# Expert activations with the prompt tokens stationary, and expert gates as one split one-hot product of 256 columns a token

## The chip, the core and the metric

The kernel runs on one core of a Trainium2 chip. A core has TensorE (matrix products into the PSUM memory), VectorE, ScalarE, GpSimd (called POOL in the rows) and SyncE, which only issues transfers; they run side by side and wait for each other through semaphores. The metric is the device time of one execution in microseconds (us); lower is better.

## The reference, cut to what matters

Two layers of a trunk; after each one's mixer comes a layer of product-key experts, the part that changes. 128 prompt tokens and 512 sample tokens go through it.

```python
q = (xb @ w_q).reshape(PEER_BLOCK, H_P, 2, D_HALF)          # 8 heads, two halves
s = jnp.einsum('thcd,hcnd->thcn', q, sub_keys)              # 128 keys a half
sv, si = lax.top_k(s, TOPK)                                 # 16 best of each half
...
best, pos = lax.top_k(cand, TOPK)                           # 16 best of 256 pairs
idx = jnp.take_along_axis(cand_idx, pos, axis=-1)           # expert = 128 * i + j
g = jax.nn.softmax(best, axis=-1)
act = jax.nn.gelu(jnp.einsum('thkd,td->thk', u_tab[idx], xb), approximate=False)
return jnp.einsum('thk,thkd->td', (g * act), v_tab[idx])
```

There are 128 x 128 = 16384 experts, each with a row of 1024 in `u_tab` and in `v_tab`; a token uses 8 x 16 = 128 of them.

## The kernel before, in words

The kernel computes the activations of all experts for all tokens as dense products, in blocks of 128 experts (one j, all 128 i), and for the 512 sample tokens also the dense gate matrix and the dense value product. For the 128 prompt tokens it gathers the chosen activations and the chosen rows of `v_tab` with indirect transfers issued by POOL (L1742, L1750), and VectorE adds them up (L1183).

Precision: a float32 factor is split into a high part (ScalarE, `wH`, L1480) and a low part (POOL, `wL`, L1731), and a product is three one-pass matmuls in the type f32r: high by high, high by low, low by high (`split_products`, L550 to L554). Matmuls of plain float32 data show as two records each.

Activation blocks: a pair of blocks shares one 128 x 2048 slice of the expert table. `act_block(b)` (L589) multiplies the block's 128 experts, stationary, with the 640 tokens, moving, as two halves of 320 columns: 8 x 2 x 3 = 48 matmuls. ScalarE takes the gelu out of PSUM (L1518) and stores each pair to DRAM (L1521). Two PSUM buffers alternate between even and odd blocks.

Gates: in blocks 48 to 111 (`B0` = 48, `NGRP` = 64 groups of 8 sample tokens) each activation block is followed by one group of the gate product (`build`, L598). For a token the gate matrix over (i, j) is a product of two one-hot matrices over its 128 choices: VectorE makes the one for i (L1148) and the one for j (L1149), and multiplies the latter by the gate weights (L1150); TensorE multiplies the two in plain float32, 128 columns a token, 8 tokens a group (L603). ScalarE copies the group from PSUM banks 4 and 5 into `gst` (L1531), in the order [i, token], so that neighbouring columns lie 64 bytes apart; every second group is stored (L1535). VectorE's one-hot matrices have two buffers, the PSUM result one.

The order on every engine is that of the program text; each waits on semaphore counts (`hot_ready`, `g_evac`, `act_gelu`, `products`). After block 127 follow the value products (L624 to L638): 64 slices of 48 matmuls of 512 columns.

Of the kernel before, what the change touches and what calls it, by code (L numbers as in the profile page):

```python
# [63 lines left out]
def trunk(nc, a, o, upto):  # L64
# [39 lines left out]
    Ad = nc.dram_tensor("expert_acts", [NBLK, P, JB, T], f32, kind="Internal").ap()  # L104
    Gd = nc.dram_tensor("expert_gates", [NBLK, P, DEC // 16, JB, 16], f32, kind="Internal").ap()
    vrows = a["v"].rearrange("l m p (b d) -> (l m p b) d", b=2)
    acts = Ad.rearrange("b p j (t o) -> (b p j t) o", o=1)
# [90 lines left out]
    abuf = sb("abuf", [P, 2, 2, T], scope=pu)  # L198
# [17 lines left out]
    sb("cs_pad", [P, 124 * KB], scope=cs)  # L216
# [4 lines left out]
    jbits = sb("jbits", [P, 5, HK], u32, scope=cs)  # L221
    jf = sb("jf", [P, 5, HK], scope=cs)
    cs.close()
    hs_ = ExitStack()
    sb("hk_pad", [P, 114 * KB], scope=hs_)
    hkT = sb("hkT", [P, 2, DEC], scope=hs_)
    hs_.close()
# [8 lines left out]
    hots_ = wide[:, 4096:8192].rearrange("p (s c t n) -> p s c t n", s=2, c=2, t=8)  # L236
    eq = PS[:, 4:6, :].rearrange("p b (a n) -> p (b a) n", n=TOPK)
    gT = PS[:, 6, :]
# [7 lines left out]
    sb("v_pad", [P, 82 * KB], scope=pv)  # L246
    WL0 = sb("WL0", [P, JV, DEC], f32r, scope=pv)
    acc0 = sb("acc0", [P, D], scope=pv)
    ubuf = sb("ubuf", [P, NGAT, D], scope=pv)
# [6 lines left out]
    rowsP = [ubuf[:, 0, :], ubuf[:, 1, :], gate_rows[:, 0, :], gate_rows[:, 1, :]]  # L256
# [36 lines left out]
    rows_moved = sem("rows_moved")  # L293
# [48 lines left out]
    with ctx, nc.Block() as block:  # L342
# [3 lines left out]
        def _(pe):  # L346
# [219 lines left out]
            def peer(l):  # L566
# [22 lines left out]
                def act_block(b):  # L589
# [6 lines left out]
                    done(feature_major_split(slot, b % 2, b % 2), ("a", l, b))  # L596

                def build(q):  # L598
                    pe.wait_ge(hot_ready, l * NGRP + q + 1)
                    if q:  # L600
                        pe.wait_ge(g_evac, l * NGRP + q)
                    for tk in range(8):
                        last = nc.tensor.matmul(PS[:, 4 + tk // 4, (tk % 4) * P:(tk % 4 + 1) * P], hots_[:, q % 2, 0, tk, :],  # L603
                                                hots_[:, q % 2, 1, tk, :], start=True, stop=True)
                    done(last, ("g", l, q))

                for b in range(N_KEYS):
                    if b == B0:
                        for t in range(1, NT):
# [4 lines left out]
                            for c in range(2):  # L614
                                nc.tensor.transpose(PS[:, 4 + t % 2, c * P:(c + 1) * P], hkt[:, t, c, :], ident[:])
# [3 lines left out]
                    if B0 <= b < B0 + NGRP:  # L619
                        build(b - B0)  # L620
# [183 lines left out]
        def _(ve):  # L804
# [243 lines left out]
            def peer(l):  # L1048
# [32 lines left out]
                for t in range(NT):  # L1081
# [27 lines left out]
                    if t == 0:  # L1109
                        for c in range(2):  # L1110
                            do(V.tensor_copy(jbits[:, c, :], hk[:, c, :]))
# [878 lines left out]
```

## Time and profile before

| | us |
|---|---|
| device time, median of 3 runs | 5550.69 (5548.08 to 5553.17) |
| profiled execution, its device time | 5550.09 |
| profiled execution, its span in the trace | 5548.3 |
| TensorE busy | 5266.7 |
| VectorE busy | 2759.8 |
| ScalarE busy | 1406.8 |

The span is the time from the first to the last instruction of the profiled execution; the device time lies 1.8 us above it. Busy times of engines overlap. A row of a timeline gives the start in us from the span's start and the duration. Matmuls are pipelined: one shows longer than the distance to the next one's start, and throughput is read from starts.

### The profile page before, as it was taken

What the parts mean: (1) busy time and instruction counts of PE and PEld (TensorE: products, weight loads), DVE (VectorE), ACT (ScalarE), POOL (GpSimd) and SP (SyncE); (2) the same over time, 40 slices, a digit from 0 to 9 for tenths busy, and PEclk for the clock granted to TensorE, in tenths of its full rate; (3) what the DMA queues carried; (4) which work ended last, traced back from release to release, by engine and by line L of the source; (5) the groups of instructions that cost most, each with busy time, mean ns of one, the idle gap of its engine ahead of it and who ended that gap; (6) DMA issues with size and microseconds to landing.
All of it is one profiled execution on the core that took longest, in us unless ns stands there. A gap on an engine that the chain in (4) does not pass through costs nothing.

```text
span 5548.3 us, 70231 instructions
## 1 busy us (share of the span) xinstructions
PE 5266.7 (95%) x30167; PEld 4632.0 (83%) x30167; DVE 2759.8 (50%) x4805; ACT 1406.8 (25%) x1508; POOL 1477.2 (27%) x831
## 2 busy tenths in 40 slices
PE   8999879999999999999799999989999999999997
PEld 3587768999999978888666668979999999878886
DVE  1135358943434136666555551279724432166666
ACT  0111011223444322222222222022234443222222
POOL 0001212332222255552111110023332222465531
PEclk9987989999999999999799999999999999999998
DMA  8410011333444468888200011022334444588883
GB/s 314 172 50 27 12 69 54 119 117 137 156 156 159 142 228 308 304 300 298 107 35 31 31 50 54 19 73 102 124 127 157 155 156 156 196 304 298 296 295 137
DMA packets 295242, 835.85 MB, mean 151 GB/s; under 512 B 23912, under 2 KB 157288, under 8 KB 242704
## 3 DMA queue, kind: packets, MB, share of 16 engines
q1 hardware_dynamic: 91680, 520.91, 25.6%
q10 hardware_dynamic: 158196, 176.07, 9.2%
q0 software_dynamic: 45056, 134.38, 7.1%
q8 instruction: 238, 3.90, 0.3%
q14 instruction: 72, 0.59, 0.0%
HBM read 674.40 MB, written 156.80 MB: 150 GB/s over the span
## 4 chain that ended last, share of the span: by engine, by line
PE 90%; DVE 5%; POOL 2%; ACT 1%; issue 1%; DMA 1%; ACTq 0%; DVEq 0%
PE PS L552 20%; PE PS L554 20%; PE PS L553 20%; PE PS L603 4%; PE PS L674 3%; PE PS L380 3%; PE PS L424 3%; PE PS L787 3%; PE PS L765 3%; PE PS L459 2%; PE PS L749 2%; POOL A L1742 1%; PE PS L544 1%; DVE EP L1296 1%; PE PS L671 1%
## 5 line engine op out<-in xcount | busy, mean ns | idle before, releaser
L552 PE MATMUL PS<-hH,wH 128*128 128x320 f32 x4608 | 1439.9, 312 | 29.5 <-DVE hL L1064 28.5
L553 PE MATMUL PS<-hL,wH 128*128 128x320 f32 x4608 | 1425.7, 309 | 0.0
L554 PE MATMUL PS<-hH,wL 128*128 128x320 f32 x4608 | 1425.6, 309 | 0.0
L1731 POOL TENSOR_TENSOR wL<-raw,wH 128x2048 fp32r<-128x2048 f32 x144 | 668.6, 4643 | 1661.4 <-ACT wH L1480 1661.4
L552 PEld LDWEIGHTS PS<-hH,wH 128*128 128x128 f32 x4608 | 867.7, 188 | 30.7 <-issue 29.2
L553 PEld LDWEIGHTS PS<-hL,wH 128*128 128x128 f32 x4608 | 867.8, 188 | 0.0
L554 PEld LDWEIGHTS PS<-hH,wL 128*128 128x128 f32 x4608 | 866.9, 188 | 0.0
L554 PE MATMUL PS<-wH,WL 128*128 128x512 f32 x2048 | 803.9, 393 | 0.0
L1480 ACT ACTIVATE wH<-raw 128x2048 fp32r<-128x2048 f32 x272 | 520.4, 1914 | 1110.3 <-PE PS L554 1039.7
L1171 DVE TENSOR_TENSOR wL<-raw,wH 128x2048 fp32r<-128x2048 f32 x128 | 293.3, 2292 | 467.0 <-ACT wH L1480 467.0
L1750 POOL DMA_INDIRECT ubuf<-in_v,idxV x256 | 354.8, 1386 | 579.6 <-DVE acc L1183 535.4
L1148 DVE TENSOR_TENSOR wide<-PS,hkT 128x1024 f32<-128x1024 f32 x128 | 156.7, 1225 | 640.5 <-PE PS L603 640.4
L1518 ACT ACTIVATE abuf<-PS 128x640 f32<-128x640 f32 x256 | 180.4, 705 | 1150.4 <-PE PS L554 1150.4
L554 PEld LDWEIGHTS PS<-wH,WL 128*128 128x128 f32 x2048 | 386.7, 189 | 86.5
L552 PE MATMUL PS<-wH,wideR 128*128 128x512 f32 x1024 | 408.1, 399 | 27.5 <-DVE wL L1171 25.9
L553 PE MATMUL PS<-wL,wideR 128*128 128x512 f32 x1024 | 405.9, 396 | 0.0
L553 PE MATMUL PS<-wL,WH 128*128 128x512 f32 x1024 | 398.5, 389 | 0.0
L552 PE MATMUL PS<-wH,WH 128*128 128x512 f32 x1024 | 398.3, 389 | 0.0
L1183 DVE SCALAR_TENSOR_TENSOR acc<-ubuf,A,acc 128x1024 f32<-128x1024 f32 x254 | 325.6, 1282 | 40.0 <-DMA ubuf<-in_v,idxV 26.9
L1742 POOL DMA_INDIRECT A<-expert_acts,idxA x256 | 296.6, 1159 | 143.1 <-issue 77.4
L1531 ACT ACTIVATE wide<-PS 128x1024 f32<-128x1024 f32 x128 | 253.0, 1977 | 138.2 <-PE PS L603 138.2
L552 PEld LDWEIGHTS PS<-wH,wideR 128*128 128x128 f32 x1024 | 194.9, 190 | 73.4 <-DVE wL L1171 27.6
(322 smaller groups left out, 6719.3 us busy)
## 6 DMA issues: line engine op xcount, KB each, us to landing
raw<-in_u SPq DMA_DIRECT2D x128, 1024.0 KB, 4.8
raw<-in_v SPq DMA_DIRECT2D x128, 1024.0 KB, 4.9
expert_acts<-abuf ACTq DMA_DIRECT2D x128, 640.0 KB, 3.0
expert_gates<-wide ACTq DMA_DIRECT2D x64, 1024.0 KB, 5.1
wide<-expert_acts SPq DMA_DIRECT2D x64, 1024.0 KB, 5.7
ring<-in_w_mod SPq DMA_DIRECT2D x48, 1024.0 KB, 6.2
wide<-expert_gates SPq DMA_DIRECT2D x16, 2048.0 KB, 11.9
gb<-expert_gates SPq DMA_DIRECT2D x16, 2048.0 KB, 12.0
```

The costliest lines, as they stand in the source:

```text
L552: nc.tensor.matmul(out, lhsH, rhsH, start=start, stop=False)
L553: nc.tensor.matmul(out, lhsH, rhsL, start=False, stop=False)
L554: return nc.tensor.matmul(out, lhsL, rhsH, start=False, stop=stop)
L603: last = nc.tensor.matmul(PS[:, 4 + tk // 4, (tk % 4) * P:(tk % 4 + 1) * P], hots_[:, q % 2, 0, tk, :], hots_[:, q % 2, 1, tk, :], start=T ...
L1171: V.tensor_tensor(wL[:, n % NSPLIT, :], raw[:, n % NRAW, :], wH[:, n % NSPLIT, :].bitcast(f32), ALU.subtract).then_inc(lo_v, 1)
L1183: V.scalar_tensor_tensor(acc0[:], ubuf[:, k % NGAT, :], A0[:, k:k + 1], acc0[:], ALU.mult, ALU.add).then_inc(acc_done, 1)
L1480: S.activation(wH[:, n % NSPLIT, :], raw[:, n % NRAW, :], ACT.Copy).then_inc(hi_ready, 1)
L1518: S.activation(abuf[:, pr % 2, half, :].rearrange("p (a t) -> p a t", a=2), PS[:, 2 * half:2 * half + 2, 0:HT], ACT.Gelu).then_inc(act_gel ...
L1531: S.activation(gst[:, s, :, (q % 2) * 8:(q % 2 + 1) * 8].rearrange("p i t -> p t i"), PS[:, 4:6, :].rearrange("p b (t i) -> p (b t) i", i= ...
L1731: G.tensor_tensor(wL[:, n % NSPLIT, :], raw[:, n % NRAW, :], wH[:, n % NSPLIT, :].bitcast(f32), ALU.subtract).then_inc(lo_u, 1)
L1742: G.indirect_dma_start(A0[:, k:k + 1], None, in_=acts, in_offset=bass.IndirectOffsetOnAxis(ap=idxA[:, k:k + 1], axis=0)).then_inc(a0_full[ ...
L1750: G.indirect_dma_start(ubuf[:, k % NGAT, :], None, in_=vrows, in_offset=bass.IndirectOffsetOnAxis(ap=idxV[:, k:k + 1], axis=0)).then_inc(g ...
```

## The change

Activations: the moving operand of a block's 8 x 3 matmuls is now the 512 sample tokens alone, in one PSUM bank (0 or 1). After every odd block the 128 prompt tokens are the stationary operand of 24 matmuls, and the pair's 256 experts the moving one (bank 2). Their gelu goes to `abuf0`, which is stored every four pairs into a DRAM tensor of its own, [token, expert]; the index arithmetic of the gathers becomes shorter.

Gates: VectorE splits the gate weights into a high and a low part, and makes for each token one f32r matrix of 256 columns, the j one-hot matrix times the high part and times the low part. One one-pass matmul of 256 columns a token gives both partial results. A group is built in two halves of four tokens, one in the middle of the activation block and one behind it, both into banks 3 and 4. ScalarE copies the high result into `gst`, and VectorE then adds the low result to it in place.

```diff
-                def build(q):
-                    pe.wait_ge(hot_ready, l * NGRP + q + 1)
-                    if q:
-                        pe.wait_ge(g_evac, l * NGRP + q)
-                    for tk in range(8):
-                        last = nc.tensor.matmul(PS[:, 4 + tk // 4, (tk % 4) * P:(tk % 4 + 1) * P], hots_[:, q % 2, 0, tk, :],
-                                                hots_[:, q % 2, 1, tk, :], start=True, stop=True)
-                    done(last, ("g", l, q))
+                    for half in range(2):
+                        for k in range(4 * half, 4 * half + 4):
+                            w = slice(k * SLICE + (b % 2) * P, k * SLICE + (b % 2 + 1) * P)
+                            last = split_products(PS[:, b % 2, :], wH[:, slot, w], wL[:, slot, w], hH[:, k, P:T], hL[:, k, P:T],
+                                                  k == 0, k == KD - 1)
+                        if half == 0 and build_group is not None:
+                            build(build_group, 0)
+                    done(last, ("a", l, b))
+                    if b % 2 == 1:
+                        if l * 64 + b // 2 >= 1:
+                            pe.wait_ge(act0_gelu, l * 64 + b // 2)
+                        for k in range(KD):
+                            w = slice(k * SLICE, (k + 1) * SLICE)
+                            last = split_products(PS[:, 2, 0:SLICE], hH[:, k, 0:P], hL[:, k, 0:P], wH[:, slot, w], wL[:, slot, w],
+                                                  k == 0, k == KD - 1)
+                        done(last, ("a0", l, b // 2))
+                    if build_group is not None:
+                        build(build_group, 1)
+
+                def build(q, c):
+                    if c == 0:
+                        pe.wait_ge(hot_ready, l * NGRP + q + 1)
+                    if q or c:
+                        pe.wait_ge(g_evac, 2 * (l * NGRP + q) + c)
+                    for tk in range(4):
+                        last = nc.tensor.matmul(PS[:, 3 + tk // 2, (tk % 2) * 2 * P:(tk % 2 + 1) * 2 * P].rearrange("p (c j) -> p c j", c=2),
+                                                hots_[:, q % 2, 0, 4 * c + tk, :], hots_[:, q % 2, 1:3, 4 * c + tk, :], start=True, stop=True)
+                    done(last, ("g", l, q, c))
...
+                link(V.tensor_copy(gH[:], gP[:, 0, :]))
+                link(V.tensor_tensor(gP[:, 1, :], gP[:, 0, :], gH[:].bitcast(f32), ALU.subtract))
+                link(V.tensor_copy(gP[:, 0, :], gH[:].bitcast(f32)))
...
-                    link(V.tensor_tensor(hots_[:, q % 2, 1], io, bc(hkT[:, 1, ts], N_KEYS), ALU.is_equal))
-                    V.tensor_tensor(hots_[:, q % 2, 1], hots_[:, q % 2, 1], bc(gT[:, ts], N_KEYS), ALU.mult).then_inc(hot_ready, 1)
-
-                for q in range(NGRP):
-                    hots(q)
+                    link(V.tensor_tensor(hots_[:, q % 2, 2], io, bc(hkT[:, 1, ts], N_KEYS), ALU.is_equal))
+                    one = hots_[:, q % 2, 2].bitcast(f32)
+                    link(V.tensor_tensor(hots_[:, q % 2, 1], one, bc(gP[:, 0, ts], N_KEYS), ALU.mult))
+                    V.tensor_tensor(hots_[:, q % 2, 2], one, bc(gP[:, 1, ts], N_KEYS), ALU.mult).then_inc(hot_ready, 1)
+
+                def gates_out(q, c):
+                    ve.wait_ge(g_high, 2 * (l * NGRP + q) + c + 1)
+                    first = (q % 2) * 8 + 4 * c
+                    out = gst[:, q // 2 % 2, :, first:first + 4].rearrange("p i t -> p t i")
+                    V.tensor_tensor(out, out, gates_[:, 1], ALU.add).then_inc(g_evac, 1)
+
+                for q in range(NGRP + 2):
+                    if q >= 2:
+                        gates_out(q - 2, 0)
+                        gates_out(q - 2, 1)
+                    if q < NGRP:
+                        hots(q)
...
+                def gate_half(q, c):
+                    s, first = q // 2 % 2, (q % 2) * 8 + 4 * c
+                    act.wait_ge(products, at["g", l, q, c])
+                    if q % 2 == 0 and c == 0 and l * 32 + q // 2 >= 2:
+                        act.wait_ge(g_stored[s], 16 * (l * 16 + q // 4))
+                    S.activation(gst[:, s, :, first:first + 4].rearrange("p i t -> p t i"), gates_[:, 0], ACT.Copy).then_inc(g_high, 1)
```

On VectorE, in the middle of the gate groups, the order before was this (line, operation, output and inputs, elements, and the semaphores waited for):

```order
L1148 TENSOR_TENSOR wide<-PS,hkT 128x1024 [waits products]
L1149 TENSOR_TENSOR wide<-PS,hkT 128x1024
L1150 TENSOR_TENSOR wide<-wide,PS 128x1024 [waits vec_chain]
L1148 TENSOR_TENSOR wide<-PS,hkT 128x1024 [waits products]
L1149 TENSOR_TENSOR wide<-PS,hkT 128x1024
```

and it is now this, at the same place (`wideR` holds the one-hot matrices, `wide` the gate block `gst`):

```order
L1177 TENSOR_TENSOR wide<-wide,PS 128x4x128 [waits g_high] x2
L1167 TENSOR_TENSOR wideR<-PS,hkT 128x1024 [waits products]
L1168 TENSOR_TENSOR wideR<-PS,hkT 128x1024
L1170 TENSOR_TENSOR wideR<-wideR,PS 128x1024 [waits vec_chain]
L1171 TENSOR_TENSOR wideR<-wideR,PS 128x1024 [waits vec_chain]
L1177 TENSOR_TENSOR wide<-wide,PS 128x4x128 [waits g_high] x2
L1167 TENSOR_TENSOR wideR<-PS,hkT 128x1024 [waits products]
```

A fourth one-hot operation (L1171) has come in, and between two groups stand the two adds of the group two before, each behind a wait for ScalarE's copy (`g_high`).

On TensorE, around the end of an odd block, a whole group used to stand behind the block:

```order
L554 MATMUL PS<-hH,wL 128x320
L603 MATMUL PS<-wide 128x128 [waits g_evac,hot_ready]
L603 MATMUL PS<-wide 128x128 x7
L552 MATMUL PS<-hH,wH 128x320 [waits act_gelu,lo_u]
L553 MATMUL PS<-hL,wH 128x320
```

and now half a group stands in the block's middle, the prompt matmuls behind the block, and the other half behind those:

```order
L561 MATMUL PS<-hH,wL 128x512
L628 MATMUL PS<-wideR 128x256 [waits g_evac,hot_ready]
L628 MATMUL PS<-wideR 128x256 x3
L559 MATMUL PS<-hH,wH 128x512
...
L561 MATMUL PS<-hH,wL 128x512
L559 MATMUL PS<-wH,hH 128x256 [waits act0_gelu]
L560 MATMUL PS<-wL,hH 128x256
...
L561 MATMUL PS<-wH,hL 128x256
L628 MATMUL PS<-wideR 128x256 [waits g_evac]
L628 MATMUL PS<-wideR 128x256 x3
L559 MATMUL PS<-hH,wH 128x512 [waits act_gelu,lo_u]
```

So TensorE now waits twice in a block for the gate block to be cleared (`g_evac`), which VectorE's add signals, where it waited once for ScalarE's copy.

On ScalarE the copy of a group (L1531, behind the gelu of its block) has become two copies of half the size (L1547), one ahead of the gelu and one behind the prompt gelu (L1570):

```order
L1511 ACTIVATE wH<-raw 128x2048 [waits products,raw_full1]
L1547 ACTIVATE wide<-PS 128x4x128 [waits g_stored,products]
L1559 ACTIVATE abuf<-PS 128x512 [waits a_stored,products]
L1547 ACTIVATE wide<-PS 128x4x128 [waits products] x2
L1559 ACTIVATE abuf<-PS 128x512 [waits products]
L1562 DMA expert_acts<-abuf 128x1024 [waits act_gelu]
L1570 ACTIVATE abuf<-PS 128x256 [waits a0_stored0,products]
L1547 ACTIVATE wide<-PS 128x4x128 [waits products]
L1579 DMA expert_gates<-wide 128x16x128 [waits g_evac]
```

The store of the gates (L1579) now waits for VectorE's add.

## Rows read from the trace of the kernel before

**Rows 1.** Page, part 1: engine, busy us, share of the span, instructions.

```profile
PE 5266.7 (95%) x30167; PEld 4632.0 (83%) x30167; DVE 2759.8 (50%) x4805; ACT 1406.8 (25%) x1508; POOL 1477.2 (27%) x831
```

**Rows 2.** Page, part 4: shares of the chain that ended last, by engine.

```profile
PE 90%; DVE 5%; POOL 2%; ACT 1%; issue 1%; DMA 1%; ACTq 0%; DVEq 0%
```

**Rows 3.** Windows: length, busy us of PE, PEld, DVE, ACT, POOL, clock, DMA, GB/s.

```profile
1500.00:1600.00 100.00, 100.00 (x726) 100.00 (x725) 39.78 (x34) 40.99 (x28) 24.53 (x6) 1.00 0.48 160
1870.00:1980.00 110.00, 110.00 (x756) 110.00 (x755) 4.30 (x2) 29.63 (x25) 32.53 (x7) 1.00 0.46 170
```

**Rows 4.** Waits: who waited for whom, us in total, times, longest.

```profile
DVE wide L1148 <- PE PS L603: 640.4, 124, 5.2
DVE ssum L1128 <- ACT wide L1524: 238.1, 2, 119.1
```

**Rows 5.** Timeline of ScalarE in plain blocks: start, duration, instruction, idle before.

```profile
1939.74 0.70 ACT L1518 ACTIVATE abuf<-PS 128x640 f32<-128x640 f32 x1 [3.96 <-PE PS L554]
...
1953.82 0.70 ACT L1518 ACTIVATE abuf<-PS 128x640 f32<-128x640 f32 x1 [3.96 <-PE PS L554]
```

**Rows 6.** Timeline of ScalarE among the value products.

```profile
2030.37 1.92 ACT L1480 ACTIVATE wH<-raw 128x2048 fp32r<-128x2048 f32 x1 [7.17 <-PE PS L554]
2041.26 1.92 ACT L1480 ACTIVATE wH<-raw 128x2048 fp32r<-128x2048 f32 x1 [8.97 <-PE PS L554]
```

**Rows 7.** Groups by form: busy us, mean ns of one, idle before, releaser.

```profile
L1531 ACT ACTIVATE wide<-PS 128x1024 f32<-128x1024 f32 x128 | 253.0, 1977 | 138.2 <-PE PS L603 138.2
...
L459 PE MATMUL PS<-ring,hT 128*128 128x256 f32 x640 | 138.5, 379 | 0.0
...
L1599 ACT ACTIVATE cpad<-PS 128x512 f32<-128x512 f32 x24 | 14.2, 591 | 0.0
...
L1306 DVE TENSOR_TENSOR wide<-wide,PS 128x512 f32<-128x512 f32 x20 | 13.8, 688 | 48.0 <-PE PS L749 48.0
...
L1598 ACT ACTIVATE cpad<-PS 128x128 f32<-128x128 f32 x24 | 6.7, 278 | 133.3 <-PE PS L674 133.3
```

**Rows 8.** Timeline of VectorE over one gate group.

```profile
1514.49 1.22 DVE L1148 TENSOR_TENSOR wide<-PS,hkT 128x1024 f32<-128x1024 f32 x1 [5.21 <-PE PS L603]
1515.63 1.21 DVE L1149 TENSOR_TENSOR wide<-PS,hkT 128x1024 f32<-128x1024 f32 x1
1516.88 1.22 DVE L1150 TENSOR_TENSOR wide<-wide,PS 128x1024 f32<-128x1024 f32 x1
1523.32 1.23 DVE L1148 TENSOR_TENSOR wide<-PS,hkT 128x1024 f32<-128x1024 f32 x1 [5.22 <-PE PS L603]
```

**Rows 9.** Timeline of TensorE around one gate product.

```profile
1512.36 0.31 PE L554 MATMUL PS<-hH,wL 128*128 128x320 f32 x1
1512.51 1.95 PE L603 MATMUL PS<-wide 128*128 128x128 f32 x16
1514.21 0.40 PE L552 MATMUL PS<-hH,wH 128*128 128x320 f32 x1
```

**Rows 10.** Timelines of ScalarE and VectorE: a hand-off.

```profile
2001.10 1.91 ACT L1480 ACTIVATE wH<-raw 128x2048 fp32r<-128x2048 f32 x1 [11.38 <-DMA expert_acts<-abuf]
...
2003.04 2.31 DVE L1171 TENSOR_TENSOR wL<-raw,wH 128x2048 fp32r<-128x2048 f32 x1 [18.35 <-ACT wH L1480]
```

**Rows 11.** Timeline of POOL behind the last activation block.

```profile
2001.56 1.17 POOL L1742 DMA_INDIRECT A<-expert_acts,idxA  x1 [32.89 <-PE PS L554]
```

**Rows 12.** Page, part 6: issues, KB each, median us to landing.

```profile
expert_acts<-abuf ACTq DMA_DIRECT2D x128, 640.0 KB, 3.0
```

**Rows 13.** Timeline of TensorE, two waits, and windows (PEclk) behind them.

```profile
223.47 0.51 PE L424 MATMUL PS<-hT,ring 128*128 128x320 f32 x1 [2.59 <-DVE hT L835]
...
223.50:226.00 2.50, 2.50 (x10) 1.00 0.97 227
...
2898.11 1.14 PE L749 MATMUL PS<-xs,EP 128*128 128x64 f32 x6 [3.01 <-DVE EP L1296]
...
2900.00:2904.00 4.00, 4.00 (x21) 0.50 0.00 0
```

More of the change, by code:

```diff
@@ L103, in trunk @@
     gdram = nc.dram_tensor("gate_rows", [DEPTH, 2, 2, D], f32, kind="Internal").ap()
-    Ad = nc.dram_tensor("expert_acts", [NBLK, P, JB, T], f32, kind="Internal").ap()
+    A0d = nc.dram_tensor("prompt_acts", [P, N_KEYS * N_KEYS], f32, kind="Internal").ap()
+    Ad = nc.dram_tensor("expert_acts", [NBLK, P, JB, DEC], f32, kind="Internal").ap()
     Gd = nc.dram_tensor("expert_gates", [NBLK, P, DEC // 16, JB, 16], f32, kind="Internal").ap()
     vrows = a["v"].rearrange("l m p (b d) -> (l m p b) d", b=2)
-    acts = Ad.rearrange("b p j (t o) -> (b p j t) o", o=1)
+    acts = A0d.rearrange("t (e o) -> (t e) o", o=1)
     mx = ExitStack()
@@ L215, in trunk @@
     cs = ExitStack()
[L216 removed]
+    sb("cs_pad", [P, 130 * KB], scope=cs)
     pos = sb("pos", [P, H_P, TOPK], u32, scope=cs)
@@ L245, in trunk @@
     WL1 = sb("WL1", [P, JV, DEC], f32r, scope=pv)
-    sb("v_pad", [P, 82 * KB], scope=pv)
+    sb("v_pad", [P, 80 * KB], scope=pv)
+    acc0 = sb("acc0", [P, D], scope=pv)
+    ubuf0 = sb("ubuf0", [P, D], scope=pv)
     WL0 = sb("WL0", [P, JV, DEC], f32r, scope=pv)
-    acc0 = sb("acc0", [P, D], scope=pv)
-    ubuf = sb("ubuf", [P, NGAT, D], scope=pv)
+    ubuf1 = sb("ubuf1", [P, NGAT - 1, D], scope=pv)
+    ubuf = [ubuf0[:]] + [ubuf1[:, i, :] for i in range(NGAT - 1)]
     pv.close()
@@ L1517, in peer @@
                         act.wait_ge(a_stored[pr % 2], 16 * (l * 32 + pr // 2))
-                    S.activation(abuf[:, pr % 2, half, :].rearrange("p (a t) -> p a t", a=2), PS[:, 2 * half:2 * half + 2, 0:HT], ACT.Gelu).then_inc(act_gelu, 1)
+                    S.activation(abuf[:, pr % 2, half, :], PS[:, half, :], ACT.Gelu).then_inc(act_gelu, 1)
                     if half == 1:
@@ L1737, in peer @@
                     pool.wait_ge(a_stored[half], 16 * 32 * (l + 1))
-                pool.wait_ge(products, at["a", l, N_KEYS - 1])
+                    pool.wait_ge(a0_stored[half], 16 * 8 * (l + 1))
+                pool.wait_ge(products, at["a0", l, 63])
                 pool.wait_ge(hot_ready, NGRP * (l + 1))
@@ L1841, in act_load @@
                         else:
-                            sp.wait_ge(products, at["g", l, NGRP - 1])
+                            sp.wait_ge(products, at["g", l, NGRP - 1, 1])
                             for half in range(2):
@@ L1854, in gate_load @@
                         elif b == 1:
-                            sp.wait_ge(products, at["a", l, N_KEYS - 1])
+                            sp.wait_ge(products, at["a0", l, 63])
                         else:
```

100 lines of the change are left out of this document (50 added, 50 removed).

## The prediction

> **What bounds the kernel now.** I read the page's first part, then the chain of waits, then windows and timelines of the expert stage. TensorE is busy for 95% of the span and VectorE for 50% [rows 1], and TensorE holds 90% of the chain that ended last [rows 2]. In the windows, one in the middle of the gate products and one in plain activation blocks, TensorE is busy for the whole window at clock 1.00 [rows 3]: there only TensorE's own work counts, and everybody else has room. VectorE waited for TensorE 124 times between two gate groups, up to 5.2 us each [rows 4]. So before the change a block's length is the sum of its matmuls. The question is whether that is still so after it.
>
> **Plain blocks (64 of the 128 in a layer).** Two gelus two blocks apart start 14.08 us apart, so 96 matmuls of 320 columns take 146.7 ns each [rows 5]. In the value products 48 matmuls of 512 columns lie between two high parts, 10.89 us, 226.9 ns each [rows 6]. Both are one pass. The line through the two has 0.418 ns a column and a fixed part of 13 ns; at 256 columns it gives 120 ns. A pair of blocks becomes 48 x 0.2269 + 24 x 0.120 = 13.77 us. The column count is the same (96 x 320 = 48 x 512 + 24 x 256); what goes is the fixed part of 24 matmuls, 0.31 us a pair. 32 plain pairs in each of 2 layers: **-20 us**. The Trainium skill, "TensorE: Matmul & The Clock Gate", section "Back-to-back issue gap", gives a fixed part of 2.5 ns, by which this term would be only 24 x 2.5 ns x 64 = -4 us; the rows of this kernel, with a weight load before every matmul, show 13 ns, and I take them.
>
> No row has a one-pass matmul of 256 columns. Below, 256 columns at the line, 120 ns; above, the f32 matmul, whose 256 columns take two records of 216 ns (138.5 us over 640 records) [rows 7]: 432 ns. I take the line, because 320 and 512 lie on it with a sensible slope; the upper end is a rival.
>
> **Gate blocks, TensorE alone.** A group now takes 8.83 us, from L1148 at 1514.49 to L1148 at 1523.32 [rows 8], of which the gate product holds 1.70 us (8 matmuls of two records) [rows 9]. After: an even block is 24 x 0.2269 + 8 x 0.120 = 6.41 us, an odd one has the 24 prompt matmuls too, 9.29 us. Were TensorE all, a pair would fall from 17.66 to 15.70 us, 64 pairs would give -125 us, and the kernel would end at 5550 - 20 - 125 = 5405.
>
> **Gate blocks, the loop through ScalarE and VectorE.** Both halves of a group write the same banks 3 and 4, so each half needs the half before it cleared away, by ScalarE's copy and then VectorE's add. VectorE runs in order: add (q,0), add (q,1), then the four one-hot operations of group q+2, then add (q+1,0). TensorE can't start half 1 of group q+1 before that last add, and add (q,1) can't start before half 1 of group q was copied. So once a block, from one half 1 to the next, this chain must be walked:
> - end of the half's product to ScalarE's start: 0.20 us (the last 320-column matmul starts at 1512.36 and its 0.31 us end at 1512.67; 0.147 us of that pass before the next one starts) [rows 9].
> - ScalarE's copy of 512 columns into places 64 bytes apart. The 1024-column copy of this kind takes 1977 ns, while 512 and 128 contiguous columns take 591 and 278 [rows 7]: fixed 0.17 us, 0.82 to 0.83 ns a column contiguous, 1.76 ns strided. Hence 0.17 + 512 x 1.76 = 1.07 us.
> - the add, d. Next start 0.08 us before its end, as L1148 is followed after 1.14 of 1.22 us [rows 8].
> - four one-hot operations: 1.14 + 1.25 + 1.25 + 1.13 = 4.77 us, from the spacing of the three of now, of which one waits for its forerunner and in future two do [rows 8].
> - the add of the next half, d, and its product, 4 x 0.120 = 0.48 us.
> - two hand-offs of 0.03 us (ScalarE's operation ends at 2003.01, VectorE starts at 2003.04) [rows 10].
>
> Together 6.50 + 2d. Even with d = 0 this is longer than the even block's 6.41 us, so the -125 us can't be had: **in even blocks VectorE, not TensorE, sets the pace**, and in odd ones from d = 1.4 on.
>
> **What d is.** No row of VectorE steps through SBUF by 64 bytes. From below: 512 contiguous columns with one PSUM operand, 688 ns [rows 7], fixed 0.155 and 1.04 ns a column. From above: reading and writing each pay ScalarE's factor 1.76/0.83 = 2.12, one after the other: 0.155 + 2 x 512 x 2.21 = 2.4 us. Between: ScalarE's own 1.76 ns a column, 1.06 us; its factor on VectorE's column time, 1.29 us. I take the middle of these two, 1.18 us, since the strided copy is the only row of this access. The Trainium skill, "Advanced Engine Details and Errata", section "SBUF Cachelines", says that accesses that each touch another 16-byte line pay a penalty; it gives no price, but by it 0.69 us would be out. The trace agrees for ScalarE's write (1977 ns against the 1020 that contiguous columns would take); for VectorE no run here shows it yet.
>
> With d = 1.18 the loop takes 8.86 us. A pair is 8.86 + 9.29 = 18.15 us against 17.66, +0.49 x 64 = **+31 us**. TensorE then waits 2.45 us in each even block.
>
> **Start of the gates.** After the last hkT copy VectorE has three new operations of 512 columns (3 x 0.69) and one more one-hot operation before the first group is ready, about 7.0 us, and TensorE now has half a block, 2.7 us, to cover it, not a whole one: 4.3 us twice, **+9 us**.
>
> **Costed at nothing.** The shorter index arithmetic: VectorE sits idle 119 us afterwards in each layer, waiting for the exponentials [rows 4]. Smaller gelus and fewer copied columns: ScalarE idles 3.96 us before each of the gelus shown [rows 5]. End of the activations: in the first layer POOL's gathers start at 2001.56 [rows 11], behind the landing of the last store; this now is a store of 512 KB issued at the same distance, with the same 2 MB gate load ahead of it. If it lands in the 3 us of a usual store instead [rows 12], some 8 us a layer are won: 0 taken, -16 kept for the range. Stores and loads move fewer bytes.
>
> **Sum.** -20 + 31 + 9 = +20 us on the profiled execution's 5550.1 us (span 5548.3), which is 0.6 us from the median 5550.7: **5570 us**. About 0.2%, 11 us, can be told from no change.
>
> **Rivals.**
> - *The add runs at the contiguous rate* (the other side). d = 0.69: loop 7.88, pair 17.17, -31 instead of +31: 5508. Before and after are equal at a pair of 17.83, a loop of 8.54, d = 1.02: that is the point from which it decides. For it: only contiguous VectorE rows exist, all at one column a cycle. Against it: ScalarE's stride.
> - *The add pays for reading and writing.* d = 2.4: loop 11.3, both blocks bound, pair 22.6: +317 instead of +31, near 5855; half way, d = 1.7, loop 9.9: +137, 5675.
> - *The clock falls at the recurring waits.* A wait of 2.59 us left it at 1.00, one of 3.01 us after sparse work was followed by 0.50 [rows 13]. If it fell for 3.5 us in each even block: +1.75 x 64 = +112, 5680. Against it: before and behind these waits TensorE is dense, as at 223 us.
> - *256 one-pass columns cost 432 ns*: +0.312 x 24 x 128 = +960 us in the prompt products alone, above 6500.
> - *TensorE alone decides*: 5405; excluded above by the loop with d = 0, unless the one-hot operations got shorter, for which no row speaks.
>
> **How the numbers follow.** Forecast (d from 0.93 to 1.4): 0.50, own range 5540 to 5600. Contiguous add or nearly (d below 0.93), together with an earlier landing: 0.27. Dear add 0.10, clock 0.10, slow 256 columns 0.02, TensorE alone 0.01. Within 0.2% lies d from 0.93 to 1.11, 0.21 taken from the forecast; slower is the rest of it, 0.29, with the three dear cases, 0.22: 0.51; faster 0.28. The range holds the contiguous case and half the dear ones: 5500 to 5690.
>
> **What would show it.** VectorE's add in the profile after: its duration is d; below 1.0 the sign turns. TensorE waiting once in two gate blocks, before the second half's product, released by the add, 2 to 3 us each, some 64 times; no wait in odd blocks. Plain pairs 13.77 us apart, prompt matmuls 120 ns apart. Clock 1.00 through the gate blocks. Wrong would make it: waits elsewhere, an add far from 1.18 us, or a landing of the last prompt store that moves the gathers.

## The result, and the profile after

The changed kernel takes 5613.6 us (median of 4 runs, 5613.2 to 5614.0) against 5550.3 us (5548.1 to 5553.2): ratio 1.0115, 95% interval 1.0103 to 1.0128. It is **slower by 1.1%**, 63 us. The forecast was 5570 us, with a chance of 0.51 for slower; the time lies 43 us above it, inside the stated range of 5500 to 5690 and outside the forecast's own 5540 to 5600.

Page of the changed kernel, part 1 and the first line of part 4 (answers to [rows 1] and [rows 2]):

```profile
PE 5193.8 (93%) x26071; PEld 4272.5 (76%) x26071; DVE 3175.5 (57%) x5183; ACT 1436.5 (26%) x1764; POOL 1474.3 (26%) x831
...
PE 81%; DVE 13%; ACT 2%; POOL 1%; issue 1%; DMA 1%; ACTq 0%; DVEq 0%
```

TensorE is busy for 73 us less and the kernel takes 63 us more. The chain says who took over: VectorE holds 13% of it instead of 5%, TensorE 81% instead of 90%.

Waits and groups by form: VectorE's add (L1177), ScalarE's copy of a half (L1547), and TensorE's gate product (L628).

```profile
PE PS L628 <- DVE wide L1177: 128.0, 64, 2.2
...
L1177 DVE TENSOR_TENSOR wide<-wide,PS 128x512 f32<-128x512 f32 x256 | 273.0, 1066 | 347.7 <-ACT wide L1547 347.7
L1547 ACT ACTIVATE wide<-PS 128x512 f32<-128x512 f32 x256 | 271.3, 1060 | 355.6 <-PE PS L628 351.4
L628 PE MATMUL PS<-wideR 128*128 128x256 f32 x1024 | 171.4, 289 | 136.1 <-DVE wide L1177 128.0 <-DVE wideR L1171 8.1
```

The first row is the forecast's wait, released by the add: 62 of the 64 recur once in two blocks with 2.0 to 2.2 us each, the other two, of 0.65 and 0.92 us, stand at the two starts of the gates. The add takes 1.07 us, ScalarE's copy 1.06; both gate starts together cost TensorE 8.1 us of waiting for one-hot matrices (last row). Now the timeline of TensorE's gate products over a pair and a half (even block's second half first; in brackets the wait), and windows over the stage of the gates and from the second half of an even block to the next product, twice (clock is the third number from the end; [rows 3] shows it before):

```profile
1503.81 0.74 PE L628 MATMUL PS<-wideR 128*128 128x256 f32 x4 [2.00 <-DVE wide L1177]
1508.72 0.64 PE L628 MATMUL PS<-wideR 128*128 128x256 f32 x4
1514.84 0.63 PE L628 MATMUL PS<-wideR 128*128 128x256 f32 x4
1518.05 0.63 PE L628 MATMUL PS<-wideR 128*128 128x256 f32 x4
1523.41 0.74 PE L628 MATMUL PS<-wideR 128*128 128x256 f32 x4 [1.99 <-DVE wide L1177]
1526.77 0.63 PE L628 MATMUL PS<-wideR 128*128 128x256 f32 x4
...
1314.00:1914.00 600.00, 536.09 (x2792) 453.66 (x2791) 421.87 (x376) 240.64 (x253) 141.92 (x31) 0.95 0.43 143
1503.80:1508.70 4.90, 4.89 (x16) 4.00 (x17) 3.00 (x3) 1.08 (x1) 1.33 (x1) 0.65 0.53 171
1523.40:1526.80 3.40, 3.39 (x17) 2.87 (x18) 1.52 (x2) 1.06 (x1) 1.34 (x1) 1.00 0.19 48
```

Two stretches with the same 16 matmuls behind the same wait of 2.0 us: one took 4.91 us with a mean granted clock of 0.65 (between the two levels, 1.2 and 2.4 GHz), the other 3.36 us at 1.00. The distances behind the 62 recurring waits fall into these two kinds: 34 of 4.86 to 4.94 us, 28 of 3.30 to 3.36. So 34 pairs lose 1.6 us each to the clock, 54 us in all. A pair without a fall takes 17.98 us, or 18.3 in every fourth pair, where the issue of the prompt store stands ahead of ScalarE's copy (forecast: 18.15); one with a fall takes 19.6 or 19.9.

ScalarE in the plain blocks ([rows 5] before) and at both ends of the first layer's gates:

```profile
1314.68 0.60 ACT L1559 ACTIVATE abuf<-PS 128x512 f32<-128x512 f32 x1 [3.09 <-PE PS L561]
...
1919.47 0.60 ACT L1559 ACTIVATE abuf<-PS 128x512 f32<-128x512 f32 x1 [0.56 <-PE PS L561]
1924.91 0.60 ACT L1559 ACTIVATE abuf<-PS 128x512 f32<-128x512 f32 x1 [4.84 <-PE PS L561]
1938.69 0.60 ACT L1559 ACTIVATE abuf<-PS 128x512 f32<-128x512 f32 x1 [4.84 <-PE PS L561]
```

Plain pairs stand 13.78 us apart (forecast 13.77). Between the first two rows lie 32 pairs of gate blocks: 604.8 us, 18.90 us a pair on average, falls included.

### The profile page after: what moved, and what is told of

Read it like the earlier page. It is cut to its first block, busy times and chain, and to the rows that moved or that the text cites. A ratio compares the mean times of both kernels' runs of the same rounds, so it can differ in the third digit from the quotient of the medians.

```text
span 5612.1 us, 62735 instructions
## 1 busy us (share of the span) xinstructions
PE 5193.8 (93%) x26071; PEld 4272.5 (76%) x26071; DVE 3175.5 (57%) x5183; ACT 1436.5 (26%) x1764; POOL 1474.3 (26%) x831
## 4 chain that ended last, share of the span: by engine, by line
PE 81%; DVE 13%; ACT 2%; POOL 1%; issue 1%; DMA 1%; ACTq 0%; DVEq 0%
PE PS L559 18%; PE PS L560 18%; PE PS L561 18%; PE PS L698 3%; PE PS L387 3%; PE PS L431 3%; PE PS L811 3%; PE PS L789 2%; PE PS L466 2%; DVE wide L1177 2%; PE PS L628 2%; PE PS L773 2%; DVE wideR L1170 1%; DVE wideR L1171 1%; POOL A L1787 1%
## 5 line engine op out<-in xcount | busy, mean ns | idle before, releaser
L559 PE MATMUL PS<-hH,wH 128*128 128x512 f32 (+1 forms) x2560 | 985.1, 385 | 29.5 <-DVE hL L1088 28.4
L560 PE MATMUL PS<-hL,wH 128*128 128x512 f32 (+1 forms) x2560 | 982.1, 384 | 0.0
L561 PE MATMUL PS<-hH,wL 128*128 128x512 f32 (+1 forms) x2560 | 980.7, 383 | 0.0
L559 PEld LDWEIGHTS PS<-hH,wH 128*128 128x128 f32 x2560 | 496.1, 194 | 105.1 <-issue 29.2
L561 PEld LDWEIGHTS PS<-hH,wL 128*128 128x128 f32 x2560 | 496.2, 194 | 87.5
L560 PEld LDWEIGHTS PS<-hL,wH 128*128 128x128 f32 x2560 | 496.1, 194 | 74.0
L1177 DVE TENSOR_TENSOR wide<-wide,PS 128x512 f32<-128x512 f32 x256 | 273.0, 1066 | 347.7 <-ACT wide L1547 347.7
L1547 ACT ACTIVATE wide<-PS 128x512 f32<-128x512 f32 x256 | 271.3, 1060 | 355.6 <-PE PS L628 351.4
L1787 POOL DMA_INDIRECT A<-prompt_acts,idxA x256 | 292.2, 1141 | 143.2 <-issue 77.4
L628 PE MATMUL PS<-wideR 128*128 128x256 f32 x1024 | 171.4, 289 | 136.1 <-DVE wide L1177 128.0
```

Of the source, the lines that this page charges most:

```text
L559: nc.tensor.matmul(out, lhsH, rhsH, start=start, stop=False)
L560: nc.tensor.matmul(out, lhsH, rhsL, start=False, stop=False)
L561: return nc.tensor.matmul(out, lhsL, rhsH, start=False, stop=stop)
L628: last = nc.tensor.matmul(PS[:, 3 + tk // 2, (tk % 2) * 2 * P:(tk % 2 + 1) * 2 * P].rearrange("p (c j) -> p c j", c=2), hots_[:, q % 2, 0, ...
L1177: V.tensor_tensor(out, out, gates_[:, 1], ALU.add).then_inc(g_evac, 1)
L1547: S.activation(gst[:, s, :, first:first + 4].rearrange("p i t -> p t i"), gates_[:, 0], ACT.Copy).then_inc(g_high, 1)
```

## Theory and rivals

Theory: the loop copy, add, four one-hot operations, add makes TensorE wait in even blocks, as forecast, and on top of it the clock falls behind about half of these waits; the rest of the change is sound. Rivals: the clock costs nothing, since VectorE sets the pace anyway; the new products or strided operations are slow by themselves; one of the two parts of the change is bad alone.

## The experiments

The kernel before took 5548.8 to 5549.0 us beside these runs; ratios are to it.

### The wait filled, and half filled

```diff
                     if build_group is not None:
+                        if b % 2 == 0:
+                            pe.wait_ge(act_gelu, gb_)
+                            for _ in range(8):
+                                nc.tensor.matmul(PS[:, 1, :], wH[:, slot, 0:P], hH[:, 0, P:T], start=True, stop=True)
                         build(build_group, 1)
```

> The changed kernel with 8 extra matmuls of 512 columns (1.81 us) in each even gate block, ahead of the second half's gate product; they write the other, free activation bank, and their result is overwritten. The loop through ScalarE and VectorE stays as it is, TensorE merely works through the 2.0 us in which it waited. Theory (18 or so of 32 pairs a layer lose 1.6 us to the lower clock that follows the wait): the clock holds at 1.00, a pair takes 17.9 to 18.1 us throughout, and the time is 5550 to 5560 us. Rival (the time is lost in the waits of the loop themselves, and the clock costs nothing where VectorE sets the pace): 5608 to 5620. Second rival (the lower clock comes from the sum of work, not from the wait): it falls as often, 5610 or more.

5567.0 us, ratio 1.0032 (1.0020 to 1.0045): 47 us less than the changed kernel, by giving TensorE more work. Window over the gates, and two gelus 32 pairs apart, 578.6 us or 18.08 us a pair:

```profile
1314.00:1880.00 566.00, 557.33 (x2994) 473.83 (x2993) 422.32 (x376) 237.67 (x250) 141.94 (x31) 1.00 0.45 149
...
1316.98 0.60 ACT L1563 ACTIVATE abuf<-PS 128x512 f32<-128x512 f32 x1 [2.85 <-PE PS L561]
...
1895.60 0.60 ACT L1563 ACTIVATE abuf<-PS 128x512 f32<-128x512 f32 x1 [0.56 <-PE PS L561]
```

The clock holds, and the pair is as long as one without a fall in the changed kernel, so 47 of the 63 us come from the clock behind the waits; the loop by itself leaves a pair at 18.08 us against 17.66 before. Both rivals are out: the clock does cost time, and with more work it no longer falls behind these waits. The time missed the expected 5550 to 5560 by 7 us, since 18.08 is the upper end of the expected 17.9 to 18.1, and the expected time went with the lower.

The same with 4 matmuls:

> The changed kernel with 4 extra matmuls of 512 columns (0.91 us) in each even gate block, where the run with 8 filled the whole wait: a wait of about 1.1 us is left, and the pair stays at 18.0 us. Theory (it is the length of the wait after which the clock falls: behind 2.0 us in 34 of 64 pairs, behind 1.6 us in 11, behind 0.8 us in none): hardly any pair shows the lower clock, 5560 to 5575 us. Rival (any wait of TensorE in this rhythm of 18 us brings it): it falls in as many pairs, and 1.6 us of it are lost in each, 5595 to 5615.

5560.8 us, ratio 1.0022 (1.0013 to 1.0031). TensorE's waits, and the window:

```profile
PE PS L632 <- DVE wide L1181: 69.8, 62, 1.3
...
1314.00:1880.00 566.00, 530.54 (x2877) 452.10 (x2878) 422.70 (x378) 238.58 (x250) 142.07 (x31) 1.00 0.46 151
```

A wait of 1.1 us is left in each pair, and no fall. It is the wait's size that matters here, not that there is one. (Of the 11 falls that the expectation counts behind waits of 1.6 us, in the run with contiguous adds below, two stand at the start of the gates; the other 9 stand behind waits of 1.9 us, and none behind one of 1.6.)

### VectorE's add moved in among the one-hot operations

```diff
                 def hots(q):
                     if q >= 2:
+                        gates_out(q - 2, 1)
                         ve.wait_ge(products, at["g", l, q - 2, 1])
...
+                    if q >= 1:
+                        gates_out(q - 1, 0)
                     one = hots_[:, q % 2, 2].bitcast(f32)
...
-                for q in range(NGRP + 2):
-                    if q >= 2:
-                        gates_out(q - 2, 0)
-                        gates_out(q - 2, 1)
-                    if q < NGRP:
-                        hots(q)
+                for q in range(NGRP):
+                    hots(q)
+                gates_out(NGRP - 2, 1)
+                gates_out(NGRP - 1, 0)
+                gates_out(NGRP - 1, 1)
```

> The changed kernel with VectorE's order alone altered: the add of half 0 of a group now stands between the second and the third one-hot operation of the next group, not behind all four; the same operations, the same number. Theory (the chain copy, add, four one-hot operations, add sets the pace of the even blocks, and the clock falls because TensorE waits there): the loop no longer holds the four operations, VectorE needs about 7.0 us a block and TensorE 6.41 and 9.29, so a pair takes 15.7 to 16.2 us instead of the mean 18.82, TensorE waits less than 0.3 us in any block, the granted clock is 1.00 through the gate blocks, and the time is 5414 to 5445 us. Rival (something else in the new blocks slows TensorE: the 256-column gate products, or the strided traffic of copy and add): the pair stays above 17.5 us and the time above 5530.

5500.8 us, ratio 0.9911 (0.9895 to 0.9928): 113 us less than the changed kernel with the same operations on every engine, the clock at 1.00, but 56 us above the end of the expected range. TensorE's waits, then ScalarE around one of them:

```profile
PE PS L628 <- DVE wide L1180: 53.0, 62, 1.2
...
1517.01 0.38 ACTq L1581 DMA_DIRECT2D expert_gates<-wide  x1
1517.49 1.92 ACT L1513 ACTIVATE wH<-raw 128x2048 fp32r<-128x2048 f32 x1 [1.63 <-DVE wide L1180]
1519.31 1.04 ACT L1549 ACTIVATE wide<-PS 128x512 f32<-128x512 f32 x1
```

Neither theory said that: the wait shrank from 2.0 to 0.85 us, and has another cause. ScalarE stood 1.63 us before the gate store, which needs the last add, then did a high part, and copied the half only at 1519.31, though its product had started at 1517.12. In the changed kernel such a copy ends at 1501.46 and the add, behind the one-hot operations, starts only at 1502.73, so ScalarE's delay was hidden. So ScalarE's order was changed as well, on top of this kernel (`store_gates` is the old wait and gate store, taken out of its place behind the second copy):

```diff
...
-                    if half == 0:
-                        high(8 + pr + 1)
                     q = b - B0
                     if 0 <= q < NGRP:
                         gate_half(q, 0)
+                    if half == 0:
+                        if 2 <= q <= NGRP:
+                            store_gates(q - 1)
+                        high(8 + pr + 1)
...
```

> The kernel with VectorE's add moved in among the one-hot operations, and ScalarE's order altered as well: at the start of an even block the copy of the half's product comes first, then the gate store of the pair before and the high part of the next weights; before, the copy stood behind both. Theory (the wait of 0.8 us that was left in even blocks after the add was moved is ScalarE's: its copy starts at 1519.31, 1.7 us after the product, because a store's wait of 1.63 us and a high part of 1.92 us stand ahead of it): the wait goes, a pair falls from 17.03 to 15.8 to 16.0 us, which is TensorE's own work, and the time from 5500.8 to 5422 to 5440 us. Rival (VectorE, with 7.0 us of operations in an even block of 6.4 us, sets the pace there): a wait of 0.5 to 0.8 us stays, 5470 to 5500.

5433.0 us, ratio 0.9792 (0.9779 to 0.9806), as the theory had it. Timeline of the gate products, from the second half of an odd block to the next one's:

```profile
1515.91 0.63 PE L628 MATMUL PS<-wideR 128*128 128x256 f32 x4
1519.13 0.63 PE L628 MATMUL PS<-wideR 128*128 128x256 f32 x4
1522.33 0.64 PE L628 MATMUL PS<-wideR 128*128 128x256 f32 x4
1525.69 0.71 PE L628 MATMUL PS<-wideR 128*128 128x256 f32 x4
1531.85 0.63 PE L628 MATMUL PS<-wideR 128*128 128x256 f32 x4
```

No wait is left on three of four products, and a pair takes 15.94 us. The one from 1522.33 to 1525.69 is 0.15 us longer than the others, and its add ends only at 1525.55: VectorE's six operations of a group stand without a gap from 1518.64 to 1525.46, 6.8 us, in an even block of 6.4.

### The prompt product split over both blocks

```diff
-                    if b % 2 == 1:
-                        if l * 64 + b // 2 >= 1:
-                            pe.wait_ge(act0_gelu, l * 64 + b // 2)
-                        for k in range(KD):
+                    if b % 2 == 0 and l * 64 + b // 2 >= 1:
+                        pe.wait_ge(act0_gelu, l * 64 + b // 2)
+                    for k in range(4 * (b % 2), 4 * (b % 2) + 4):
...
+                    if b % 2 == 1:
                         done(last, ("a0", l, b // 2))
```

> The changed kernel with the 24 prompt matmuls of a pair split, 12 in the even and 12 in the odd block; nothing else moves. Both blocks then hold 7.85 us of TensorE's work against a loop of 8.63. Theory (the loop sets the pace of even blocks only because the prompt product stands in the odd ones): TensorE waits about 0.8 us in every block instead of 2.0 in every second one, a pair takes 17.3 us; with the clock at 1.00 that is 64 x (18.82 - 17.26) = 100 us less, 5514. If the shorter waits let the clock fall as often as now, 5570. Rival (the loop isn't what TensorE waits for): no change, 5613.

5523.5 us, ratio 0.9954 (0.9937 to 0.9970). Waits, two of them in the timeline, and the window:

```profile
PE PS L628 <- DVE wide L1177: 73.4, 124, 0.6
...
1501.47 0.74 PE L628 MATMUL PS<-wideR 128*128 128x256 f32 x4 [0.58 <-DVE wide L1177]
1504.79 0.63 PE L628 MATMUL PS<-wideR 128*128 128x256 f32 x4
1510.17 0.74 PE L628 MATMUL PS<-wideR 128*128 128x256 f32 x4 [0.58 <-DVE wide L1177]
...
1314.00:1840.00 526.00, 491.17 (x2660) 419.88 (x2659) 406.86 (x363) 230.84 (x242) 136.01 (x30) 1.00 0.47 156
```

This measures the loop: from wait to wait 8.70 us, where 6.50 + 2 x 1.07 makes 8.64. The time lies 10 us above the expected 5514, as a pair takes 17.4 us and not 17.26. With the loop untouched and the work in even halves, the change is 25 us faster than before.

With both orders altered and the prompt product split:

> The kernel with both orders altered (the add among the one-hot operations, ScalarE's copy first), and the 24 prompt matmuls of a pair split 12 and 12 over its two blocks. Theory (with both orders altered TensorE's own work is all, 15.7 us a pair whichever block holds it): within 10 us of the kernel with both orders altered. Rival (VectorE's 7.0 us are too much for an even block of 6.41 us, not for two blocks of 7.85): 30 to 60 us faster than that kernel, at 5420 to 5440.

5417.9 us, ratio 0.9762 (0.9748 to 0.9775), the fastest of all: 2.4% below the kernel before and 3.5% below the changed one. The 15 us against the kernel with both orders lie between the two expectations (the rival's 5420 to 5440 supposed that kernel at 5470 to 5500). TensorE in a window, and the gate products of one block:

```profile
1314.00:1840.00 526.00, 525.73 (x2932) 458.70 (x2931) 427.44 (x377) 243.38 (x262) 157.71 (x34) 1.00 0.52 173
...
1505.79 0.63 PE L628 MATMUL PS<-wideR 128*128 128x256 f32 x4
1509.00 0.64 PE L628 MATMUL PS<-wideR 128*128 128x256 f32 x4
1513.62 0.63 PE L628 MATMUL PS<-wideR 128*128 128x256 f32 x4
```

A block takes 7.83 us here. On average over a layer's gate blocks a pair takes 15.75 us, against 16.01 with the orders alone; 64 times the difference is 17 us, about the 15. So VectorE's work did hold up the even blocks, by 0.26 us a pair, less than the rival said. TensorE's own work is 7.85 a block by the forecast's numbers: the 5405 us that the prediction called unreachable in the order given are nearly reached in another order.

### The two parts alone

The activations alone, with the gates as before (one f32 product of 128 columns a token after the whole block, ScalarE alone clears it):

```diff
-                    if build_group is not None:
-                        build(build_group, 1)
+                    if build_group is not None:
+                        build(build_group)
...
-                    for tk in range(4):
+                    for tk in range(8):
...
-                                                hots_[:, q % 2, 0, 4 * c + tk, :], hots_[:, q % 2, 1:3, 4 * c + tk, :], start=True, stop=True)
+                                                hots_[:, q % 2, 0, tk, :],
+                                                hots_[:, q % 2, 1, tk, :], start=True, stop=True)
...
```

> One part of the change alone: prompt tokens stationary with 256 experts moving and 512 sample tokens moving, their own store and gather addresses, but the gates as before (one f32 product of 128 columns a token, after the whole block, cleared away by ScalarE alone). Theory (this part is sound, 24 fixed parts of 13 ns a pair, and all that was lost was lost in the gate part): 128 pairs of 0.31 us less than before, 5505 to 5515 us, TensorE without a wait in the gate blocks. Rival (this part costs time too, by the prompt store of 512 KB that lands late, or by the prompt product that stands in odd blocks only and leaves the even ones too short for VectorE's three one-hot operations of 3.5 us): 5550 or more.

5510.8 us, ratio 0.9931 (0.9914 to 0.9948). TensorE is busy for the whole window, clock 1.00:

```profile
1314.00:1840.00 526.00, 526.00 (x3136) 466.43 (x3135) 217.03 (x183) 224.97 (x181) 137.61 (x30) 1.00 0.48 157
```

The 0.31 us a pair is real, 38 us over 128 pairs.

The gates alone, with the activations as before, in two versions. In the first the low gates lay in SBUF, since PSUM is full: the old activations hold four banks, the gate products two, the transposed gates and the row of indices one each. The line that makes the fourth one-hot operation, against that of the changed kernel:

```diff
-                    V.tensor_tensor(hots_[:, q % 2, 2], one, bc(gP[:, 1, ts], N_KEYS), ALU.mult).then_inc(hot_ready, 1)
+                    V.tensor_tensor(hots_[:, q % 2, 2], one, bc(gH[:, ts].bitcast(f32), N_KEYS), ALU.mult).then_inc(hot_ready, 1)
```

> The other part of the change alone: the gates as split products of 256 columns with VectorE's add, and the activations as before (all tokens moving, 2 x 320 columns, no prompt product in the odd blocks). Theory (the two parts hurt only together: the loop of 8.7 us is longer than an even block of 6.41 us, which is that short only because the prompt product of 2.88 us stands in the odd block): every block now holds 8.83 - 1.70 + 0.96 = 8.09 us of TensorE's work against the loop of 8.7, TensorE waits 0.6 us in each, the clock stays at 1.00, a pair takes 17.4 us against 17.66, -15 us, and the start of the gates costs 7: 5540 to 5548 us, a little under the kernel before. Rival (the gate part is bad by itself, by its waits or by the clock behind them): 5570 or more.

5883.9 us, ratio 1.0605 (1.0591 to 1.0620). The miss was not in the part but in this edit: VectorE's fourth one-hot operation in two successive groups, and GpSimd's low part:

```profile
1510.22 1.23 DVE L1165 TENSOR_TENSOR wideR<-wideR,gH 128x1024 fp32r<-128x1024 f32 x1
...
1520.53 4.59 DVE L1165 TENSOR_TENSOR wideR<-wideR,gH 128x1024 fp32r<-128x1024 f32 x1
...
1519.48 4.56 POOL L1760 TENSOR_TENSOR wL<-raw,wH 128x2048 fp32r<-128x2048 f32 x1 [18.40 <-ACT wH L1505]
```

The operation takes 1.23 us alone and 4.59 beside GpSimd's subtraction, which lasts to 1524.04; TensorE then waits up to 4.6 us, and the clock falls behind it (0.88 from 1310 to 1870). The Trainium skill, "SBUF — State Buffer", section "Who interferes with whom", has this: a VectorE instruction with two SBUF inputs contends with a GpSimd instruction that reads SBUF. The trace agrees: 3.4 us more, once a pair.

So the run was repeated with that operand in PSUM:

```diff
-                    V.tensor_tensor(hots_[:, q % 2, 2], one, bc(gH[:, ts].bitcast(f32), N_KEYS), ALU.mult).then_inc(hot_ready, 1)
+                    V.tensor_tensor(hots_[:, q % 2, 2], one, bc(gT[:, ts], N_KEYS), ALU.mult).then_inc(hot_ready, 1)
```

> The gate part alone once more, with one operand moved: the fourth one-hot operation, which read two operands in SBUF and took 4.6 us instead of 1.22 whenever GpSimd's 4.56-us low part ran beside it, now multiplies by the gate column in PSUM, as the third does. The high half stands in for the low one by this, so that the gates in the output are not right; the instructions and their number are the same. Theory (the two parts of the change hurt only together, and the run before was slow by GpSimd's lock alone): VectorE's fourth operation takes 1.22 us throughout, every block has 8.09 us of TensorE's work against a loop of 8.7, waits are 0.6 us, the clock stays at 1.00, a pair takes 17.4 us, 5538 to 5548. Rival (the gate part alone is slow for another reason too): 5570 or more.

5550.1 us, ratio 1.0001 (0.9992 to 1.0010). Groups and TensorE's waits:

```profile
L1165 DVE TENSOR_TENSOR wideR<-wideR,PS 128x1024 fp32r<-128x1024 f32 x128 | 156.2, 1221 | 4.4
...
PE PS L616 <- DVE wide L1171: 62.0, 124, 0.6
```

1.22 us again, beside GpSimd too (one starts at 1513.88, within GpSimd's 1512.84 to 1517.48); 0.5 us of waiting in each block, no fall of the clock behind these waits. The gate part alone neither wins nor loses; the time is 2 us above the expected range, with 8.75 us a block instead of 8.7. The two parts alone make -38 and +1 us, together +63: some 100 us come from their meeting in the even blocks.

### The add on contiguous columns

```diff
+                    flat = gH[:].bitcast(f32).rearrange("p (t i) -> p t i", t=4)
-                    V.tensor_tensor(out, out, gates_[:, 1], ALU.add).then_inc(g_evac, 1)
+                    if c == 0:
+                        V.tensor_tensor(flat, out, gates_[:, 1], ALU.add).then_inc(g_evac, 1)
+                    else:
+                        V.tensor_tensor(flat, g4, gates_[:, 1], ALU.add).then_inc(g_evac, 1)
```

> The changed kernel with VectorE's adds writing 512 contiguous columns into a scratch tile; half 0 still reads its first operand from places 64 bytes apart, half 1 reads contiguous columns. The low half of the gates is left out of the output by this. Theory (the add takes 1.07 us because of the 64-byte steps): half 1 takes 0.69 us, as the contiguous operations of the kernel before do, half 0 between 0.69 and 1.06, whichever of reading and writing pays. The loop falls from 8.7 to 7.95 to 8.3 us and TensorE's wait in even blocks from 2.0 to between 1.25 and 1.6; with the clock at 1.00 the time is 5515 to 5540, and if the lower clock still follows half of these waits, 5565 to 5590. Rival (the steps cost nothing, the second operand in PSUM does): 1.06 us in both, 5613.

5551.3 us, ratio 1.0002 (0.9993 to 1.0012). The two forms, and TensorE's waits:

```profile
L1181 DVE TENSOR_TENSOR gH<-wide,PS 128x512 f32<-128x512 f32 x128 | 130.6, 1020 | 5.0 <-ACT wide L1553 5.0
L1183 DVE TENSOR_TENSOR gH<-hkT,PS 128x512 f32<-128x512 f32 x128 | 88.1, 688 | 329.4 <-ACT wide L1553 329.4
...
PE PS L628 <- DVE gH L1181: 104.1, 63, 1.9
...
1437.98 0.74 PE L628 MATMUL PS<-wideR 128*128 128x256 f32 x4 [1.60 <-DVE gH L1181]
1441.30 0.63 PE L628 MATMUL PS<-wideR 128*128 128x256 f32 x4
...
1455.86 1.08 PE L628 MATMUL PS<-wideR 128*128 128x256 f32 x4 [1.91 <-DVE gH L1181]
1460.76 0.64 PE L628 MATMUL PS<-wideR 128*128 128x256 f32 x4
```

The time fell between the two cases expected, as the falls did. The wait is 1.60 us in 48 pairs, and 1.91 in the 14 where the prompt store's issue stands before. The lower clock followed 9 of these 14 (the next product then starts 4.90 us later, as at 1455.86), and none of the 48 (3.32 us, as at 1437.98).

## Why the prediction was right, and where it was off

- **Plain pairs, -20.** 13.78 us against 13.77, so the fixed part of 13 ns held; the prompt matmuls start 120 ns apart, so the rival of 432 ns is out; the activations alone bring 38 us over 128 pairs. Right.
- **VectorE sets the pace in even blocks.** Right by place, number and size: 62 waits of 2.0 to 2.2 us (forecast 64 of 2.45), none in odd blocks. The loop was 6.50 + 2d; it measures 8.70 with d = 1.07. That taking the four one-hot operations out of the loop frees 113 us, some 50 of them the clock's, shows that it is this loop.
- **d.** I took 1.18, the middle of 1.06 and 1.29; it is 1.07, the number that ScalarE's 1.76 ns a column gave. That they meet is luck as far as the runs show: ScalarE's copy steps only where it writes, while VectorE's add takes 1.02 us with stepped reading alone. The contiguous-rate rival (5508) was wrong for this access and right for the contiguous one, 0.69.
- **Gate blocks, +31.** A pair without falls takes 18.08 us on average with the wait filled, against 17.66: +27. Near, by two errors that cancel: with d as measured the forecast's own sum is 8.64 + 9.29 = 17.93, +17. The other 10 us are in the main a loop that is 0.06 us longer and the prompt store ahead of ScalarE's copy in every fourth pair (18.3), which the forecast did not have.
- **Start, +9.** 8.1 us of waiting against 4.3 twice. Right; that the clock falls behind both of these waits as well (0.70 and 0.75 up to the next product) was not in the sum.
- **End of the activations, 0.** The gathers start 12.6 us behind the last activation matmul's start (2036.50 against 2023.93), before the change 12.9. Right.
- **"Clock 1.00 through the gate blocks".** This is the step that failed. The rival of the clock had 0.10 with +112 us, 1.75 in each of the 64 even blocks; the rows show 1.6 us in 34 of 62, 54 us, and filling the wait gives back 47. The argument against it was dense work on both sides of a 2.59-us wait that had left the clock at 1.00 [rows 13]. That row shows one wait, not one in each 18 us, and the trace of the kernel before speaks against the argument elsewhere. Windows ahead of that wait, and around another, of 1.87 us, with TensorE busy on both sides (clock is again the third number from the end):

```profile
216.00:220.80 4.80, 4.80 (x31) 4.64 (x29) 4.19 (x14) 4.49 (x14) 1.20 (x2) 0.68 0.01 2
...
3453.92 6.25 PE L787 MATMUL PS<-ring,yT 128*128 128x128 f32 x39 [1.87 <-DVE yT L1319]
...
3447.00:3452.00 5.00, 5.00 (x40) 3.96 (x38) 5.00 (x9) 2.93 (x8) 0.00 (x0) 1.00 0.00 0
3453.90:3457.90 4.00, 3.98 (x23) 3.98 (x24) 0.00 (x0) 3.94 (x5) 0.00 (x0) 0.63 0.00 0
```

Ahead of the wait at 223 us the mean clock was 0.68, so it was not a wait amid full speed; and a single wait of 1.87 us, at 1.00 before it, was followed by 0.63. In the changed kernel the same wait was followed by either level.

Sum: -20 + 27 + 8 + 54 = +69. In the trace, the time from the first block's gelu to the last one's grew from 1010.9 us in each layer to 1046.3 and 1043.1, +68; the span grew by 63.8. The difference was won outside the activation blocks, where the forecast had nothing: each layer's value products take 2.1 us less (721.1 and 720.7 before, 719.0 and 718.6 after); no run says why. The total lies within the stated range by the margin that the dear rivals had given it: the forecast's own terms came to +20, and the 54 us were those of a rival at 0.10. With the clock held by extra matmuls the changed kernel takes 5561 to 5567 us, where 5570 was forecast.

**Open.** In the changed kernel the lower clock followed 11 of 14 waits of 2.1 to 2.2 us and 23 of 48 of 2.0; with the contiguous adds 9 of 14 of 1.9 and none of 48 of 1.6; in the runs with a recurring wait of 1.3 us or less, none. So the size of the recurring wait matters, and work in its place prevents the fall. Why one wait of 2.0 us is followed by the lower clock and the next is not, is not settled.

## What to carry to other kernels

Cutting the bound engine's work in one block only helps as long as the shortest block is still longer than the loop through the other engines: sum that loop in program order, block by block, before counting the saving. Where it is longer, first look at the order: an add between two long operations, a copy ahead of a store, and work spread over two blocks turned +63 us into -131 with the same instructions. And price a recurring wait of TensorE with what the clock does behind it: here a wait of 2 us cost up to 1.6 us more. Before setting such a price at nothing, look through all waits of that size in the trace before: one that left the clock alone does not speak for the others.

## What the runs showed of the hardware

- VectorE over 512 columns with one operand in PSUM: 688 ns when both SBUF accesses are contiguous, 1020 ns when the operand is read in steps of 64 bytes, 1066 when it is written so too. Stepped reading costs 332 ns, stepped writing in addition only 46; what stepped writing alone would cost, no run shows. The Trainium skill, "Advanced Engine Details and Errata", section "SBUF Cachelines", names a penalty for accesses that each touch another line; the trace agrees, and gives the price.
- Two operands in SBUF made a VectorE operation of 1.23 us take 4.59 beside a GpSimd operation of 4.56; one of them in PSUM brought it back to 1.22, with GpSimd's operation running beside it.
- Matmuls that nobody needs made the changed kernel 47 to 53 us faster, where they took the place of a wait: the granted clock stayed at 1.00, which had been 0.95 over the gate blocks.
